# Dilated attention in a hybrid layer: four residual buffers, loads spread over a head pair, and the last product of each pair on VectorE

### Which function is being tuned?

```python
h = rms_norm(x, norm_g)
z = h @ w_in
a_val, a_glu, a_gate, q, k, v, b_gate = jnp.split(z, SPLIT_POINTS, axis=-1)
# mixer A: GLU, causal depthwise conv, LayerNorm, swish, pointwise projection
u = causal_depthwise_conv(a_val * jax.nn.sigmoid(a_glu), conv_w, conv_b)
u = jax.nn.silu(layer_norm(u, conv_norm_g, conv_norm_b)) @ conv_pw_w + conv_pw_b
y_a = u * jax.nn.silu(a_gate)
# mixer B: 16 heads of 64; patterns (window, dilation) = (128,1), (512,4), (2048,16)
o = dilated_attention_mixture(rms_norm(q), rms_norm(k), v)
y_b = o.reshape(bsz, s, ATTN_WIDTH) * jax.nn.silu(b_gate)
y = jnp.concatenate([y_a, y_b], axis=-1) @ w_out
return x + y
```

### Which lines change?

The number of buffers for the tiles of x (`xr`) goes from two to four, and each is requested four tiles ahead. The space comes from the gates (`sg`), which have one buffer for a head pair instead of two, loaded in four parts. The loads of the next pair, which were issued together at its first unit, are issued over the pair: keys at unit 0, queries at 6, values at 8, 10, 12 and 14, gates at 20, 23 and at 4 and 8 of the next. The request of a residual tile now comes ahead of the other loads of the same unit. The product of numerator and gated inverse, L326 on GpSimd, is done for all head pairs by VectorE after its masks and fill, as L1248 did for the last head pair.

```diff
-    xr = [sb("xr0", [128, 512], F32), None]
+    xr = [sb("xr0", [128, 512], F32)]
...
-    xr[1] = sb("xr1", [128, 512], F32)
+    xr.append(sb("xr1", [128, 512], F32))
...
-    sg[0] = sb("sg0", [128, 4, 512], BF16)
-    sg[1] = sb("sg1", [128, 4, 512], BF16)
+    sg = sb("sg", [128, 4, 512], BF16)
+    for i in range(2, 4):
+        xr.append(sb(f"xr{i}", [128, 512], F32))
...
             if hp:
                 gate_inverse(e, hp - 1, 2)
-                mix_b(e, hp - 1, 2)
                 gate_inverse(e, hp - 1, 3)
-                mix_b(e, hp - 1, 3)
...
             for g in range(2):
                 gate_inverse(e, hp, g)
-                if hp < 7:
-                    mix_b(e, hp, g)
...
-    def sp_sg(e, hp):
-        if hp >= 2:
-            e.wait_ge(*T.at("ginv", (hp - 2, 3)))
-        e.dma_start(out=sg[hp % 2][:], in_=sg_s[hp].rearrange("p (g n) -> p g n", g=4)).then_inc(*T.dma(f"sg{hp % 2}", hp))
+    def sp_sg(e, hp, g):
+        if hp:
+            e.wait_ge(*T.at("ginv", (hp - 1, g)))
+        e.dma_start(out=sg[:, g, :], in_=sg_s[hp][:, 512 * g:512 * g + 512]).then_inc(*T.dma(f"sg{g}", hp))
...
         for it in range(NIT):
             hp, i = it // 24, it % 24
+            for n in range(48):
+                if part_at(n) == it:
+                    sp_part(e, n)
             if 1 <= hp < 7:
                 if i == 0:
                     e.wait_ge(*T.at("S", 24 * hp - 1))
                     sp_keys(e, hp + 1)
-                if i == 10:
-                    sp_sg(e, hp + 1)
-            if 1 <= hp < 7 and i == 0:
-                e.wait_ge(*T.at("O", 24 * (hp - 1) + 7))
-                sp_v1(e, hp + 1)
-            if hp < 7 and i in (14, 18, 22):
-                g = (i - 14) // 4
+                if i == 6:
+                    sp_queries(e, hp + 1)
+                if i in (8, 10, 12, 14):
+                    e.wait_ge(*T.at("O", 24 * (hp - 1) + 7))
+                    sp_v1(e, hp + 1, (i - 8) // 2)
+            if hp and i in (4, 8):
+                sp_sg(e, hp, 2 + (i - 4) // 4)
+            if hp < 7 and i in (20, 23):
+                sp_sg(e, hp + 1, (i - 20) // 3)
+            if hp < 7 and i in (15, 19, 23):
+                g = (i - 15) // 4
                 e.wait_ge(*T.at("O", 24 * hp + 8 + 4 * g + 3))
                 sp_vc(e, 4 * hp + 4 + g)
-            if hp and i == 2:
+            if hp and i == 3:
                 e.wait_ge(*T.at("O", 24 * hp - 1))
                 sp_vc(e, 4 * hp + 3)
-            for n in range(48):
-                if part_at(n) == it:
-                    sp_part(e, n)
...
         if n == 0:
-            sp_parx(e, 0)
-            sp_parx(e, 1)
+            for i in range(4):
+                sp_parx(e, i)
         e.wait_ge(*T.at("pot", n))
-        if n + 2 < 48:
-            sp_parx(e, n + 2)
+        if n + 4 < 48:
+            sp_parx(e, n + 4)
...
-            e.wait_ge(*T.at(f"xr{n % 2}", n))
+            e.wait_ge(*T.at(f"xr{n % 4}", n))
...
-            if p - 1 in INV and INV[p - 1][0] == 7:
+            if p - 1 in INV:
                 hp, g = INV[p - 1]
...
                 e.wait_ge(*T.at("ginv", (hp, g)))
-                e.tensor_tensor(out=MB(hp)[:, 512 * g:512 * g + 512], in0=tot_of(hp, g)[0][:], in1=lnr[g % 2][:], op=ALU.mult
-                                ).then_inc(*T.up("mixc", g))
+                m = e.tensor_tensor(out=MB(hp)[:, 512 * g:512 * g + 512], in0=tot_of(hp, g)[0][:], in1=lnr[g % 2][:], op=ALU.mult)
+                m.then_inc(*(T.up("mixb", (hp, g)) if hp < 7 else T.up("mixc", g)))
```

More of the change, by code:

```diff
@@ L180, in build_once @@
     ot = [otv[:, 2 * i:2 * i + 2, 0, 3] for i in range(4)]
-    vp1, kT, qb, sg = [None] * 2, [None] * 2, [None] * 2, [None] * 2
+    vp1, kT, qb = [None] * 2, [None] * 2, [None] * 2
     pos[0] = LN_END
@@ L314, in pool_attn @@
             load_wo(e, 2 - i, i, 8)
[L316 to L325, removed]
-        e.tensor_tensor(out=MB(hp)[:, 512 * g:512 * g + 512], in0=tot_of(hp, g)[0][:], in1=lnr[g % 2][:], op=ALU.mult
-                        ).then_inc(*T.up("mixb", (hp, g)))
     def taps(e, c):
@@ L910, in sp_gates, with sp_queries, sp_v1 @@
         sp_keys(e, 0)
-        sp_v1(e, 0)
+        sp_queries(e, 0)
+        for g in range(4):
+            sp_v1(e, 0, g)
     def sp_keys(e, hp):
         e.dma_start(out=kT[hp % 2][:], in_=kT_s[hp].rearrange("p (g n) -> p g n", g=4)).then_inc(*T.dma(f"kT{hp % 2}", hp))
+    def sp_queries(e, hp):
         e.dma_start(out=qb[hp % 2][:], in_=q_s[hp].rearrange("p (g b n) -> p g b n", g=4, b=4)).then_inc(*T.dma(f"qb{hp % 2}", hp))
[L917 to L920, removed]
+    def sp_v1(e, hp, g):
+        e.dma_start(out=vp1[hp % 2][32 * g:32 * g + 32], in_=v_s[hp, g, 480:1024, :].rearrange("(i x) e -> x i e", x=32)
+                    ).then_inc(*T.dma(f"vp{hp % 2}_{g}", hp))
     def sp_vc(e, n):
@@ L937, in sp_attn @@
             sp_vc(e, n)
-        sp_sg(e, 0)
+        for g in range(4):
+            sp_sg(e, 0, g)
         sp_keys(e, 1)
-        sp_v1(e, 1)
-        sp_sg(e, 1)
+        sp_queries(e, 1)
+        for g in range(4):
+            sp_v1(e, 1, g)
         for it in range(NIT):
             hp, i = it // 24, it % 24
+            for n in range(48):
+                if part_at(n) == it:
+                    sp_part(e, n)
             if 1 <= hp < 7:
@@ L990, in sp_part @@
         if n == 0:
-            sp_parx(e, 0)
-            sp_parx(e, 1)
+            for i in range(4):
+                sp_parx(e, i)
         e.wait_ge(*T.at("pot", n))
-        if n + 2 < 48:
-            sp_parx(e, n + 2)
+        if n + 4 < 48:
+            sp_parx(e, n + 4)
         e.dma_start(out=pair(part_s[n]), in_=ot[n % 4]).then_inc(*T.dma(f"ost{n % 4}", ("p", n)))
     def sp_parx(e, n):
-        e.dma_start(out=xr[n % 2][:], in_=rows(xres, n // 16, n % 16)).then_inc(*T.dma(f"xr{n % 2}", n))
+        e.dma_start(out=xr[n % 4][:], in_=rows(xres, n // 16, n % 16)).then_inc(*T.dma(f"xr{n % 4}", n))
     def pe_fill(e, a, b):
@@ L1043, in dve_fill @@
             e.wait_ge(*T.at("part", n))
-            e.wait_ge(*T.at(f"xr{n % 2}", n))
+            e.wait_ge(*T.at(f"xr{n % 4}", n))
             if n >= 4:
                 e.wait_ge(*T.at(f"ost{n % 4}", ("p", n - 4)))
-            e.tensor_tensor(out=ot[n % 4], in0=pair(bank(6 + n % 2)), in1=pair(xr[n % 2][:]), op=ALU.add).then_inc(*T.up("pot", n))
+            e.tensor_tensor(out=ot[n % 4], in0=pair(bank(6 + n % 2)), in1=pair(xr[n % 4][:]), op=ALU.add).then_inc(*T.up("pot", n))
     def unit(it):
@@ L1202, in gate_inverse @@
         e.wait_ge(*T.at("inv", (hp, g)))
-        if g == 0:
-            e.wait_ge(*T.at(f"sg{hp % 2}", hp))
-        e.tensor_tensor(out=lnr[g % 2][:], in0=lnr[g % 2][:], in1=sg[hp % 2][:, g, :], op=ALU.mult).then_inc(*T.up("ginv", (hp, g)))
+        e.wait_ge(*T.at(f"sg{g}", hp))
+        e.tensor_tensor(out=lnr[g % 2][:], in0=lnr[g % 2][:], in1=sg[:, g, :], op=ALU.mult).then_inc(*T.up("ginv", (hp, g)))
     def dve_mask(e, n):
@@ L1244, in dve_attn @@
                     dve_fill(e, f)
-            if p - 1 in INV and INV[p - 1][0] == 7:
+            if p - 1 in INV:
                 hp, g = INV[p - 1]
+                if hp == 0 and g == 0:
+                    e.wait_ge(*T.at("sgst0", 6))
+                    e.wait_ge(*T.at("sgst1", 7))
+                    e.wait_ge(*T.at("sws0", 6))
+                    e.wait_ge(*T.at("sws1", 7))
                 e.wait_ge(*T.at("ginv", (hp, g)))
-                e.tensor_tensor(out=MB(hp)[:, 512 * g:512 * g + 512], in0=tot_of(hp, g)[0][:], in1=lnr[g % 2][:], op=ALU.mult
-                                ).then_inc(*T.up("mixc", g))
+                m = e.tensor_tensor(out=MB(hp)[:, 512 * g:512 * g + 512], in0=tot_of(hp, g)[0][:], in1=lnr[g % 2][:], op=ALU.mult)
+                m.then_inc(*(T.up("mixb", (hp, g)) if hp < 7 else T.up("mixc", g)))
     def fill_at(f):
```

### What did one profiled run look like?

How to read it: one execution, slowest core, us unless ns; L and a number is a source line. 1 busy time by engine, 2 the same in 40 slices (tenths; PEclk the granted TensorE clock), 3 DMA queues, 4 the chain that set the end, 5 groups by cost and what they waited for, 6 DMA issues and landing times.

```text
span 1598.9 us, 28241 instructions; the slowest of 8 cores (1584.8 to 1598.9 us)
## 1 busy us (share of the span) xinstructions
PE 1538.0 (96%) x10572; PEld 767.1 (48%) x10572; DVE 631.9 (40%) x847; ACT 644.4 (40%) x959; POOL 317.3 (20%) x212
## 2 busy tenths in 40 slices
PE   3999999999999999999999999999999989899999
PEld 0444444444444444555555444444555545554444
DVE  2413234324411333343334180002887767674224
ACT  2542542542431444022222366413776667672000
POOL 1012430440310001432244000000332223221000
PEclk9999999999999999999999999999999999999999
DMA  9792344144175101335333456843575797875797
GB/s 252 134 223 58 121 136 143 39 138 146 40 126 98 41 27 50 64 84 102 69 64 78 92 113 159 164 92 82 132 156 142 202 233 221 219 227 152 216 281 257
DMA packets 200243, 214.74 MB, mean 134 GB/s; under 512 B 113200, under 2 KB 166960, under 8 KB 194608
## 3 DMA queue, kind: packets, MB, share of 16 engines
q1 hardware_dynamic: 176672, 158.94, 33.7%
q0 software_dynamic: 15664, 39.85, 16.2%
q10 hardware_dynamic: 7776, 14.16, 2.9%
HBM read 189.78 MB, written 62.98 MB: 158 GB/s over the span
## 4 chain that ended last, share of the span: by engine, by line
PE 86%; DMA 7%; DVE 3%; SPq 2%; issue 1%; ACT 1%; DVEq 0%; ACTq 0%
PE PP L696 14%; PE PP L460 14%; PE PP L733 14%; PE PP L480 13%; PE PP L494 7%; PE PP L1264 5%; PE PP L1123 4%; PE PP L1013 4%; DMA xr<-xres 3%; PE PP L1025 3%; PE PP L1084 3%; PE PP L1258 2%; DMA out<-otv 2%; PE PP L714 1%; DMA xp<-xT 1%
## 5 line engine op out<-in xcount | busy, mean ns | idle before, releaser
L460 PE MATMUL PP<-hT,wk 128*128 128x512 bf16 x1024 | 236.1, 385 | 6.8 <-DVE hT L443 6.8
L1159 ACT ACTIVATE pt<-PP 128x1024 bf16<-128x1024 f32 x192 | 195.0, 1023 | 87.9 <-PE PP L1084 87.3
L696 PE MATMUL PP<-hT,ring 128*128 128x416 bf16 x1280 | 229.3, 339 | 0.0
L1212 DVE TENSOR_TENSOR pt<-pt,masks 128x1024 bf16<-128x1024 bf16 x192 | 150.6, 803 | 188.9 <-ACT pt L1159 188.2
L480 PE MATMUL PP<-wv,hT 128*128 128x512 bf16 x1024 | 223.6, 379 | 0.2 <-ACT vst L611 0.2
L733 PE MATMUL PP<-hT,ring 128*128 128x512 bf16 x1024 | 221.5, 379 | 0.0
L696 PEld LDWEIGHTS PP<-hT,ring 128*128 128x128 bf16 x1280 | 125.1, 98 | 100.9
L460 PEld LDWEIGHTS PP<-hT,wk 128*128 128x128 bf16 x1024 | 101.0, 99 | 133.2 <-issue 15.8
L480 PEld LDWEIGHTS PP<-wv,hT 128*128 128x128 bf16 x1024 | 100.0, 98 | 123.4 <-issue 4.1
L733 PEld LDWEIGHTS PP<-hT,ring 128*128 128x128 bf16 x1024 | 100.2, 98 | 120.8
L336 POOL TENSOR_TENSOR wcv<-tapc,half 128x6144 bf16<-128x6144 f32 x8 | 85.0, 10628 | 297.7 <-DMA tapc<-taps 169.6
(11 more groups left out here) (92 smaller groups left out, 1617.1 us busy)
## 6 DMA issues: line engine op xcount, KB each, us to landing
xp<-xT SPq DMA_DIRECT2D x28, 1024.0 KB, 12.9
ring<-wsm POOLq DMA_DIRECT2D x32, 512.0 KB, 8.4
out<-otv SPq DMA_DIRECT2D x64, 256.0 KB, 5.0
xr<-xres SPq DMA_DIRECT2D x48, 256.0 KB, 4.4
part_s<-otv SPq DMA_DIRECT2D x48, 256.0 KB, 4.5
kT_s<-kTo SPq DMA_DIRECT2D x16, 512.0 KB, 2.9
v_s<-vst SPq DMA_DIRECT2D x32, 256.0 KB, 3.5
kT<-kT_s SPq DMA_DIRECT2D x8, 1024.0 KB, 7.9
```

Of the source, the lines that this page charges most:

```text
L460: m = e.matmul(bank(KB[hp % 4]), lhsT=wk[hp][:, c, :], rhs=hT[:, c, (k % 4) * 512:(k % 4) * 512 + 512], start=(c == 0), stop=(c == 15))
L696: m = e.matmul(bank(b + n % 2)[:, 0:CH], lhsT=w[:, ck, :], rhs=hT[:, ck, CH * k:CH * k + CH], start=(ck == 0), stop=(ck == 15))
L1159: e.activation(out=pt[n % 4][:], in_=PP[n % 2][:], func=AF.Exp, scale=0.125).then_inc(*T.up("exp", n))
L1212: e.tensor_tensor(out=pv, in0=pv, in1=m2, op=ALU.mult).then_inc(*T.up("mask", n))
```

### What were the times without the change?

| | us |
|---|---|
| profiled execution | 1600.78 |
| its span on the slowest core (core 3) | 1598.9 |
| spans of the 8 cores | 1584.8 to 1598.9 |
| lowest of three timed runs | 1601.94 |
| TensorE busy | 1538.0 (96%) |
| VectorE busy | 631.9 (40%) |
| ScalarE busy | 644.4 (40%) |
| GpSimd busy | 317.3 (20%) |
| 192 masks L1212, VectorE | 150.6, 803 ns each |

### Faster or slower?

Faster: a run takes 1.7% less time than it did.

The kernel after is faster by 1.7%: the ratio of its time to that of the kernel before is 0.9834, with a 95% interval of 0.9814 to 0.9854. Its runs took 1572.06 to 1575.80 us beside 1599.34 to 1602.09 us. Runs in which one die had a lower granted clock took longer (with them the medians are 1622.34 and 1669.94 us) and are left out of every time and ratio here, and where a profile has such a die, as that of the kernel after and that of the last experiment, the other die alone is read.

A forecast was written before the change was run, and what follows sets the result against it. The prediction took TensorE as close to setting the pace in the residual stage, held up by late tiles and slow masks; 1601 - 18 - 5 = 1578 us, range 1565 to 1594.

The forecast's parts named there:

- The sum: Whole kernel: 1601 us less 18 for late residual tiles and 5 for masks slowed by GpSimd's product, giving 1578 us.
- the side: Whole kernel: change within 2% (chance 0.79), rather than faster by over 2% (0.18) or slower by over 2% (0.03).
- The step on the lead: Residual stage: late tiles lose 24 us; requesting four ahead, about 16 us instead of 8, brings 18 back.
- The step on the product: Residual stage: masks beside GpSimd's last product lose 15 us over about 22 double steps; moving it brings 5 back.
- VectorE's load: Residual stage: the product costs VectorE 0.68 us, about what the masks get back, so it stays at nearly 80%.
- The strongest way to the other side: VectorE sets the pace: 28 added products delay TensorE 19 us, spread loads bring back only 10, giving 1610 us.
- What was to stay: Before 1218 us, TensorE is busy 111 of 113 us and nothing comes back; first tiles are still requested when needed.

The follow-up runs named there:

- the last experiment: The kernel after with two residual buffers and the next pair's loads requested together again; ratio 1.0019 to the kernel before.

### Why was the prediction right in its sum and where its steps missed?

**The main cause.** Before, TensorE was held up because the tiles of x for the residual tiles of the output projection came late, mostly because their requests stood behind the loads of the next head pair in SyncE's queue. VectorE works in order, so while its addition waited for a tile, the copies and masks that TensorE needs waited too. With the new buffers and the spread loads alone, and the product still on GpSimd, the kernel took 0.9831 of the time before. With the product moved and nothing else changed it took 0.9985. With the product moved but both two buffers and the burst of loads restored it took 1.0019. VectorE's wait for these tiles fell from 27.9 us in the mean of the cores to 2.3 us by buffers and spreading alone.

**The sum.** It forecast 1578 us, 18 us from the tiles and 5 from the product, and the runs took 1572.06 to 1575.80 us. The time and the side were right. From the tiles the stage (first to last residual matmul, mean of the cores) fell from 228.4 to 209.0 us, 19.4 us. From the product it fell further to 203.0 us, 6 us; the intervals of the ratios are too wide to show these 6 us, and they rest on the traces. So the sum held, but two of the steps under it did not, the lead and the loss by the product.

**The step on the lead.** It said that a tile requested two tiles ahead has about 8 us and one requested four ahead about 16, against transfers of 6 to 10 us, and that the full DMA engines make the tiles late. The 8 us failed. The lead counts from the request, and the request itself was late: SyncE issues in order, and on core 3 the four value loads of the next pair held its queue for 4.4 to 6.4 us, and the next request for 2.8 to 3.8 more. Of the 12 waits there (31.2 us), seven (18.9 us) were for tiles whose request left 4.3 to 5.8 us after its buffer was free, behind these loads. It left 3.2 to 4.4 us before VectorE wanted the tile, and the tile landed 4.6 to 7.6 us after it, so by these landings each would have been in time with 8 us. Three waits (5.8 us) were as the prediction had it: the request left at once and the transfer was slow, up to 10.1 us. The other two were the first tile (3.6 us) and one behind ten other loads of x (3.0 us).

With two buffers kept and the loads spread, the stage took 211.8 us, 17 less than before. With four buffers and the loads together it took 210.4 us; the tiles of x came in time except the first, so the longer lead does work, but the stores stood behind the loads, and VectorE waited 8.5 us in the mean of the cores for its output buffers. Both kernels had the product moved as well, which alone gave nothing. So either part gives most of the gain, which the prediction did not say, and both are needed only for the last 7 to 9 us. Transfers did not get faster: a tile of x landed in 6.2 us (median, core 3, in the stage) where it had taken 4.4. Spreading the loads relieves both SyncE's queue and the DMA engines, and no run separates the two.

The Trainium skill, on the page Perfetto Trace Analysis, section What "DMA-bound" means, lists the sequencer of the issuing engine as one of the things a kernel can be bound by, seen as a track solid with DMA slices. This trace agrees in the stretches at a pair's start: SyncE's queue there is solid for 10 to 15 us before, and for 13 us with the loads together.

**The step on the product.** Two masks took 2.22 us beside GpSimd's product and 1.28 without, and the prediction took GpSimd's product for the cause. That was right. With GpSimd doing the product a second time into a buffer that nobody reads, the masks rose from 712 to 807 ns in the mean of the cores, TensorE's waits for them from 1.4 to 9.8 us and the stage from 203.0 to 215.7 us. But the loss by it was put too high. The prediction counted 22 double steps (two pairs of units in 6.85 us and not 6.16), 15 us, and expected a third back. Core 3 had 12 steps of 3.70 to 3.77 us beside the 3.08 of a free one, which make 8 us, and most of the other 31 of its 38.5 us lay in the steps at late tiles. Nearly all of what slow masks cost came back: TensorE's waits for masks were 6.1 to 7.0 us with the product on GpSimd and the tiles in time, and 1.1 to 2.2 with it on VectorE. That 5 us forecast met 6 measured is luck: a loss too large was multiplied by a share too small.

It also missed that the terms do not add: the product moved alone gave 0.1 us of stage, as the time won was waited for at the next late tile (33.4 us of wait in place of 27.9). Its 6 us exist only once the tiles come in time.

The Trainium skill, on the page SBUF — State Buffer, section Who interferes with whom, says that a VectorE instruction with two SBUF inputs contends with a GpSimd instruction that reads SBUF, that this contention is an exclusive lock, and that a VectorE instruction with at most one SBUF input outside the two-port modes does not contend. The trace agrees on both: the pair of masks that met the product ended 1.15 us after it, close to the 1.28 us of a free pair, and the two sums, which read one input from PSUM, took 1.29 us beside GpSimd's product with the gate.

**VectorE's load.** It said that VectorE "stays at nearly 80%". That share was wrong: in the stage it had been busy 156.8 of 222 us on core 3, 71%, because it waited for tiles, and afterwards 82%. It does not set the pace at 82%. The strongest way to the other side, each added product delaying TensorE fully, did not come: TensorE's waits for masks in the stage are 1.1 to 2.2 us. How much room is left is not shown. The stage was 215.7 us with both engines doing the product and 209.0 with GpSimd alone, but the first kernel also has a second release and ran on another chip.

**What was to stay.** That nothing comes back before the residual tiles begin was right (1218.1 and 1217.8 us at their start, core 3). So was that the first tile stays late: one wait of 3.1 us.

### What carries over to other kernels?

When a tile arrives late, look first at when its request left, not only at how many buffers it has. A queue that issues in order holds a small urgent load behind a burst, and the store behind both; spreading the burst and deepening the buffers then cover for one another, so test each alone and both undone. A second gain that lies between two late arrivals shows nothing until the arrivals are repaired, so measure it on top of the repair and not on the kernel before. And work moved from GpSimd to VectorE can pay although VectorE is the busier of the two, if it stops GpSimd from meeting the VectorE operations that TensorE waits for.

### What was not expected of the hardware?

Issuing a load on SyncE's queue mostly takes 0.33 to 0.55 us, but where the four value loads (136 KB each) were asked for together, the issues took 4.4 to 6.4 us for the four on core 3 of the kernel before, and 7.09 us once with four buffers, where the request behind them took 3.95 us. The queue of the kernel with two buffers and the loads together once spent 10.18 us on the same four. With the loads spread, one request of a tile still took 4.90 us. The traces do not show what holds an issue up.

GpSimd's product mostly kept its length (median 1.27 us, at most 1.79, in the kernel before, where it met the masks), so VectorE bore most of the loss.
